# A decoder step on one core: the order of the sample attention's jobs, and when its results are exchanged

**Profile.** One profiled execution on the slowest core, in us unless ns is written; L12 is line 12 of the kernel. 1 busy time (PEld: TensorE's weight loads), 2 busy tenths in 40 slices (PEclk: granted clock), 3 DMA queues, 4 the chain that ended last, 5 costly groups with the idle time before them and its releaser, 6 DMA issues. The chain is left out here.

```text
span 1640.1 us, 27038 instructions
## 1 busy us (share of the span) xinstructions
PE 1461.0 (89%) x11343; PEld 1342.2 (82%) x11343; DVE 871.5 (53%) x1590; ACT 383.5 (23%) x891; POOL 82.5 (5%) x76
## 2 busy tenths in 40 slices
PE   6999899889968797989766689999989999999998
PEld 5778789789958586868543389899988999999998
DVE  3555256848633556564433355545746746465563
ACT  3543023222232344454221231000003101000000
POOL 1000001100011111111100000000000000000000
PEclk8999999999967697979678789999999999999999
DMA  9232035151321000010258442333240332323321
GB/s 351 72 116 97 13 95 184 56 201 57 119 53 53 0 1 1 2 52 2 100 190 312 175 124 79 107 99 95 91 156 26 104 104 78 103 80 99 93 88 53
DMA packets 115649, 159.03 MB, mean 97 GB/s; under 512 B 6040, under 2 KB 106840, under 8 KB 112779
## 3 DMA queue, kind: packets, MB, share of 16 engines
q1 hardware_dynamic: 111886, 122.76, 23.4%
q0 software_dynamic: 2304, 33.56, 5.1%
q10 hardware_dynamic: 1348, 1.12, 0.2%
HBM read 145.04 MB, written 16.66 MB: 99 GB/s over the span
## 5 line engine op out<-in xcount | busy, mean ns | idle before, releaser
L330 PE MATMUL ps<-uH,wh 128*128 128x260 f32 x576 | 165.9, 288 | 8.7 <-DVE wt L301 8.7
L330 PE MATMUL ps<-hH,wh 128*128 128x260 f32 x512 | 144.9, 283 | 2.6 <-DVE hT L301 2.6
L330 PE MATMUL ps<-mergedH,wh 128*128 128x260 f32 x512 | 145.7, 285 | 0.0
L330 PE MATMUL ps<-mergedT,wh 128*128 128x260 f32 x512 | 144.8, 283 | 0.0
L330 PE MATMUL ps<-hT,wh 128*128 128x260 f32 x512 | 144.8, 283 | 0.0
L330 PE MATMUL ps<-mergedH,wl 128*128 128x260 f32 x512 | 144.5, 282 | 0.0
L330 PE MATMUL ps<-hH,wl 128*128 128x260 f32 x512 | 144.5, 282 | 0.0
L457 PE MATMUL ps<-XT,w 128*128 128x256 f32 (+1 forms) x512 | 125.5, 386 | 6.3 <-DVE XT L520 6.0
L330 PEld LDWEIGHTS ps<-uH,wh 128*128 128x128 f32 x576 | 109.9, 191 | 13.6 <-DVE wt L301 8.9
L330 PE MATMUL ps<-uL,wh 128*128 128x260 f32 x384 | 109.1, 284 | 0.0
L330 PE MATMUL ps<-uH,tw 128*128 128x260 f32 x384 | 109.0, 284 | 0.0
(11 more groups left out here) (525 smaller groups left out, 3470.8 us busy)
## 6 DMA issues: line engine op xcount, KB each, us to landing
wt<-in_w_ff SPq DMA_DIRECT2D x32, 1024.0 KB, 5.4
wt<-in_w_in SPq DMA_DIRECT2D x15, 1024.0 KB, 5.7
tw<-in_w_in SPq DMA_DIRECT2D x12, 1024.0 KB, 5.3
ring<-in_cache_mem_kv SPq DMA_DIRECT2D x4, 2048.0 KB, 11.2
w<-in_cmp_w SPq DMA_DIRECT2D x8, 512.0 KB, 7.7
ring<-in_cache_win_kv SPq DMA_DIRECT2D x2, 2048.0 KB, 9.8
out_s_win<-in_cache_win_kv SPq DMA_DIRECT2D x1, 4088.0 KB
scratch_uhigh<-uH SPq DMA_DIRECT2D x1, 2080.0 KB
```

The costliest lines, as they stand in the source:

```text
L330: ins = pe.matmul(out, lhsT(i, c), rhs(j, c), start=(first and c == 0 and k == 0), stop=(last and c == chunks - 1 and k == 2))
```

**Starting point.**

- time, median of 3 (lowest to highest): 1644.3 us (1639.56 to 1644.61)
- profiled execution: time, span: 1641.88 us, 1640.1 us
- granted TensorE clock, mean: 0.925
- PE busy: 1461.0 us (89%)
- DVE busy: 871.5 us (53%)
- ACT busy: 383.5 us (23%)
- sample attention in the span: about 808 to 943 us

**Reference program.**

```python
o_sel = sel_attend(qg, ksb, vsb, idx, q_pos)              # 2048 cached tokens, in pages that a table names
o_win = window_attend(qg, win_kv[:, :, 0], win_kv[:, :, 1], kw_pos, q_pos)   # last 512 tokens
o = g[..., 0:1] * o_cmp + g[..., 1:2] * o_sel + g[..., 2:3] * o_win
...
def mem_attend(q, kv):                                    # 256 memory tokens, 4 heads of 128
    s = jnp.einsum('bthd,bmhd->bhtm', q, kv[:, :, 0]) * MEM_SCALE
    p = jax.nn.softmax(s.astype(jnp.float32), axis=-1).astype(q.dtype)
    return jnp.einsum('bhtm,bmhd->bthd', p, kv[:, :, 1]).reshape(B, T, MEM_Q)
```

**Patch.** The jobs of a round are taken in the order selected, memory, sliding. The requests for loads follow the order of the jobs, so the memory keys and values take the ring's fifth and sixth slots and the sliding rows the seventh. The exchange at the end waits until the results of all jobs have been written, and the memory results come back behind those of the other branches without a wait of their own.

```diff
-        jobs = [(br, r) for r in range(R4) for br in ("sel", "win", "mem")]
+        jobs = [(br, r) for r in range(R4) for br in ("sel", "mem", "win")]
...
                 sp.wait_ge(c_scr, 16 * R4)
                 for k in range(2):
-                    sp.wait_ge(o_scr[k], 16 * ((NJ - 1 + 1 - k) // 2))
+                    sp.wait_ge(o_scr[k], 16 * (NJ // 2))
                 for i, br in enumerate(("cmp", "sel", "win")):
                     for g in range(NG):
                         sp.dma_start(obr[:, i, g * HPG * HD:(g + 1) * HPG * HD].rearrange("b (h d) -> b h d", d=HD),
                                      scr[br][:, g * HPG:(g + 1) * HPG, g * HD:(g + 1) * HD]).then_inc(back, 16)
-                sp.wait_ge(o_scr[(NJ - 1) % 2], 16 * (NJ // 2))
                 for h in range(MH):
```

**Predicted.** The prediction took chains of waits, not arithmetic, to bound the changed stage. It summed 4.2 us for later gathers and 5.8 us for the open exchange to 10 us more, and forecast 1654.5 us, range 1649 to 1660.5.

**After the run.** Slower: a run takes 0.57% more time than it did.

The change made the kernel slower: 1648.7 us is the median of 20 runs (1639.84 to 1657.7), against 1639.36 us (1632.37 to 1645.09) for 20 runs of the kernel before. The ratio is 1.0057 with a 95% interval of 1.0039 to 1.0075, which is 9.3 us (6.4 to 12.3). The profiled execution has a span of 1646.9 us at a mean granted clock of 0.922, with 1459.7 us of PE busy. The amount of work is the same; only its places and waits differ.

A forecast was written before the change was run, and what follows sets the result against it.

The forecast's parts named there:

- loss of 10 us: Whole changed stage: later second-round start, 4.2 us, plus the open write and return at the end, 5.8 us.
- "Slower": Whole kernel: the change makes it slower, chance 0.87, against 0.10 for within 0.3% and 0.03 for faster.
- The gathers, 4.2 us: First round: selected values and the release of the second round's gathers come later, so that round starts about 4.2 us late.
- The four extra units: First round, ahead of the selected values: four more key units at the memory units' pace cost 3.5 to 4.4 us.
- the middle of the round gains nothing: First round: what a stall on a shorter memory softmax saves is lost in TensorE's wait for gathers.
- The second round, no change: Second round: same work reordered, 0.5 us off for a shorter softmax stall, 0.5 us added for the exposed sliding softmax.
- The exchange, 4.8 to 6.5 us: Stage end: last scaling, write and return lie open, 5.7 to 7.5 us against 0.95 before; 5.8 in the sum.
- The trip from the write's issue to the gating: Stage end: 7.1 us in the rows, taken as 5.3 to 7.1 us since the write may shrink.
- The strongest way to the other side: Gathers move less than the values; trip alone costs about 5 us, less 2 us; near 1647 us, within 0.3% (chance 0.10).

**Why the direction came out, the size partly by luck, and the time did not.**

The main cause of the slower kernel is the exchange of the results, which the changed order leaves without cover. Before, the last job was the memory one, whose results the gating does not need, and the sliding results went to DRAM and back while it ran: from the start of the last scaling (VectorE's step before a job's results are written) to the gating, which ends the stage, it took 0.95 us. After, the sliding job is the last, and the same stretch takes 5.20 us: 4.25 of the 8.48 us by which the stage, the sample attention, grew from 134.14 to 142.62 us. With the exchange in the changed order freed of its wait for the last job, 3.90 us of it came back (stage 138.74 us against 142.62). With the second round alone in the changed order, and the gathers released as before, it took 5.26 us. The second cause is the gathers: the memory job's eight key units (four TensorE transposes each) ahead of the first round's selected values, instead of the sliding job's four, release the second round's gathers 3.0 us later, and the segment that ends behind them, from the start of the stage to the second round's selected softmax, grew by 2.93 us, from 89.32 to 92.25. With the gathers released 4.6 us later in the order before, and nothing else changed, TensorE began on the last rows that it waited for 4.2 us later.

**The predicted time, 1654.5 us with a range of 1649 to 1660.5: wrong.** The step that failed is the base. The prediction laid a loss of 10 us on 1644.3 us, the median of three runs. Twenty runs of the kernel before have a median of 1639.36 us, so the base was 4.9 us too high, and the measured 1648.7 us lies 0.3 us below the range. The same 10 us on 1639.36 us give 1649.4 us, which the range holds. The three runs spanned 1639.56 to 1644.61 us and the profiled execution took 1641.88; a range around a median of three should have been laid so that it also holds for a base at their lower end. The sum was also not kept to: 1644.3 and 10 are 1654.3 and not 1654.5 us.

**The loss of 10 us: near, in part by luck.** It was measured as 9.3 us (6.4 to 12.3) on the whole kernel and as 8.48 us in the traces of the stage. None of its three terms came out: the gathers were put 1.3 us too high (4.2 against 2.93), the second round 1.3 us too low (nothing against 1.30) and the exchange 1.55 us too high (5.8 against 4.25). The first two misses cancel.

**"Slower", with a chance of 0.87: right**, and by the two mechanisms that were named, gathers that are released later and an exchange that lies open.

**The gathers, 4.2 us: right in kind, too large.** The four extra units were priced at 3.5 to 4.4 us (the rate of 0.83 us each that was read gives 3.3 for the lower end), and did cost 3.6 us, from the start of the selected softmax to that of the next scores (10.30 us before, 13.91 after, with other scores, those of the memory job). But the turns of the first selected probabilities behind them went faster, 1.09 us for eight transposes where before they took 1.55 us; the transposes of the four added units had run ahead of the scores, and the granted clock over those eight was 1.00 after (849.60 to 850.40) against 0.59 before (848.70 to 850.00). So the release moved by 3.0 us and the loss there was 2.93. That the middle of the round gains nothing held: TensorE came to the second round at 61.6 us in both kernels and then waited.

**The second round, no change: missed by 1.30 us.** It was taken as the same work in another order, with 0.5 us gained on one softmax stall and 0.5 us lost on another. From its selected softmax to the start of the last scaling it took 40.34 us before and 41.64 after. The prediction charged the four units that move ahead of the selected values to the first round alone, but they move in the second round too: from the selected softmax to the scaling of the selected results it took 20.93 us before and 22.98 after, which are these rows' starts less 898.13 and 898.42:

```profile
919.06 0.35 DVE L2271 TENSOR_SCALAR osb<-ps,st 128x128 f32<-128x128 f32 x1 [2.02 <-PE ps L2077]
```

```profile
921.40 0.35 DVE L2270 TENSOR_SCALAR osb<-ps,st 128x128 f32<-128x128 f32 x1 [2.02 <-PE ps L2077]
```

From there to the next job's scaling the changed order gained 1.75 us (12.88 before, 11.13 after), and from that to the last job's it lost 1.00 (6.53 and 7.53). In three traces with the changed order in this round that first part took 22.97 to 22.98 us, and in three with the order selected, sliding, memory 19.88 to 20.93, so it is the order's doing. How much of the whole segment is stays open: with the order selected, sliding, memory it took 38.51, 40.34 and 40.95 us, and 1.56 us of the first difference are one group of products, 3.48 us at a granted clock of 0.54 and 1.92 us at 1.00. In three traces with the changed order it took 41.64, 41.64 and 42.09 us.

**The exchange, 4.8 to 6.5 us: too large; it was 4.25.** The trip from the write's issue to the gating was taken from the rows as 5.3 to 7.1 us and took 4.81. The term that was mis-sized is the write: from its issue to that of the first return it took 3.83 us before (932.32 to 936.15) and 1.61 after (940.45 to 942.06), less even than the 2.0 us of the memory write, which made the lower end. From the first return to the gating it was nearly the same, 3.27 and 3.20 us. In the trace before, the write's 64 KB took 3.8 us to land, while loads issued ahead of it (two reloads of 2080 KB and a weight tile) came to their end: the DMA engines moved 359 GB/s in its first 1.7 us (932.32 to 934.00) and 9 GB/s in its last 1.7 (934.40 to 936.10), 178 GB/s over the whole. After, those loads were done, the engines moved 39 GB/s, which is the write itself, and the same 64 KB landed in 1.5 us. The rows are, in this order, the first return before, from SyncE's timeline; the write among the DMA issues (KB each, median us to landing), before and after; and the busy-time table over the two stretches (us from the span's start and length, busy time and count of PE, PEld, DVE, ACT, POOL, then clock, DMA share, GB/s), before and after:

```profile
936.15 0.64 SPq L2127 DMA_DIRECT2D ring<-scratch_cmp  x2
```

```profile
scratch_win<-osb ACTq DMA_DIRECT2D x1, 64.0 KB, 3.8
```

```profile
scratch_win<-osb ACTq DMA_DIRECT2D x1, 64.0 KB, 1.5
```

```profile
932.30:936.10 3.80, 1.63 (x10) 0.66 (x14) 0.91 (x3) 0.97 (x3) 0.00 (x0) 0.87 0.56 178
```

```profile
940.40:942.10 1.70, 0.00 (x0) 0.00 (x0) 0.01 (x1) 0.00 (x0) 0.00 (x0) 1.00 0.14 39
```

The Trainium skill's page "DMA: Bandwidth & Descriptors", section "Issuing engines are not separate DMA queues", says that transfers of the scalar, sync and gpsimd engines "will ultimately run on the same 16 DMA engines and interleave with each other"; by that a write on ScalarE's queue shares with SyncE's reloads, and the traces agree, with 3.8 us beside reloads and 1.5 us without. The same page, section "Latency and other measured facts", gives the access to HBM as 0.2 us on average and 2 us under high load; the 2.3 us between the two landings are somewhat more than the 1.8 us between those figures, and no run here takes apart what they consist of.

**The strongest way to the other side, near 1647 us, with gathers that move less than the values:** it did not come. The gathers moved with the values, by 3.0 us. With their issue delayed by 4.61 us in the order before and nothing else changed, the second round's selected softmax came 5.50 us later: 4.2 us of wait, and 1.3 us of TensorE's work behind it at a lower granted clock, 0.55 against 0.90.

**What to carry to other kernels.**

When jobs can change places, look first at who needs the last one's result: put last the job whose result the next step does not wait for, so that a round trip through DRAM (here 4.8 us for 64 KB) runs under it. Then look at what the end of each job releases; work put ahead of a release moves the loads behind it, and where TensorE already waits for those loads, it pays for nearly all of it (here 2.9 of 3.0 us, and 4.2 of 4.6 with the release alone delayed). Count such work in each round in which it moves. And take the base of a predicted time from the spread of the runs, not from the middle of three.

**What had not been expected.**

The same 64 KB write took 1.5 us with the DMA engines otherwise idle and 3.8 us behind reloads. In two more traces with the order selected, sliding, memory in the second round it took 2.5 us (930.38 to 932.95, at 150 GB/s) and 1.8 us (929.42 to 931.22, at 142 GB/s). By these rates some 680, 390 and 260 KB moved in the three stretches with reloads, the write among them, so it landed the sooner the less was left of the reloads. A wait that is moved to a quieter moment can so cost less than its row says. And a chain of short products behind waits is not the same length in every trace: the last memory products took 3.48 or 1.92 us by the granted clock, 0.54 or 1.00, with the same instructions, which moves this stage by more than some of the terms of the sum.
